# A block-diagonal inverse for each pair of heads in the RWKV-7 solving product

### What does this kernel compute?

```python
def step(S, inp):
    r_t, k_t, v_t, w_t, kk_t, a_t = inp
    sa = jnp.einsum('bhij,bhj->bhi', S, -kk_t)
    S = S * w_t[:, :, None, :] + sa[..., None] * (kk_t * a_t)[:, :, None, :] + v_t[..., None] * k_t[:, :, None, :]
    return S, jnp.einsum('bhij,bhj->bhi', S, r_t)

s_new, ys = lax.scan(step, s0.astype(f32), (tm(r_h), tm(k_h), tm(v_h), tm(w_h), tm(kk), tm(a_h)))
```

### What was edited?

`t64` grows from 64 to 128 columns per pair. The inverse of the first head of a pair goes to partitions 0 to 63 and columns 0 to 63, that of the second to partitions 64 to 127 and columns 64 to 127; the two other blocks are cleared once, before the first chunk. Each write of a part of the inverse (the left 32 columns on ScalarE, the right 32 on VectorE) becomes two writes, one of each half of the partitions. The solving product is then one 128x128 by 128x64 matmul per pair, where it was two of 64x64 by 64x64. `u0` moves to another region, since the wider `t64` takes its place, and the counts that others wait for are doubled.

```diff
-        t64 = S4.take(8, CH)
-        u0 = S4.take(8, CH)
+        t64 = S4.take(8, P)
...
         s_h = [S6.take(8, CH), s_second]
+        u0 = S6.take(8, CH)
...
-                v.wait_ge(t64_diag, NCK)
+                v.wait_ge(t64_diag, 2 * NCK)
...
-                    pool.wait_ge(t64_diag, c)
+                    pool.wait_ge(t64_diag, 2 * c)
...
-                nc.scalar.activation(t64[:, :, 0:32], pp[0][:, :, 32:CH], ACT.Copy, scale=own_half[:, 0:1]
-                                     ).then_inc(t64_diag, 1)
+                for h, p in enumerate(HEADS):
+                    nc.scalar.activation(t64[p, :, CH * h:CH * h + 32], pp[0][p, :, 32:CH], ACT.Copy,
+                                         scale=own_half[p, 0:1]).then_inc(t64_diag, 1)
...
-                nc.vector.scalar_tensor_tensor(out=t64[:, :, 32:CH], in0=pp[1][:, :, 32:CH], scalar=own_half[:, 1:2],
-                                               in1=one_bank(5, CH)[:, :, 32:CH], op0=ALU.mult, op1=ALU.add
-                                               ).then_inc(t64_off, 1)
+                for h, p in enumerate(HEADS):
+                    nc.vector.scalar_tensor_tensor(out=t64[p, :, CH * h + 32:CH * h + CH], in0=pp[1][p, :, 32:CH],
+                                                   scalar=own_half[p, 1:2], in1=one_bank(5, CH)[p, :, 32:CH],
+                                                   op0=ALU.mult, op1=ALU.add).then_inc(t64_off, 1)
...
+            for h, p in enumerate(HEADS):
+                nc.vector.memset(t64[p, :, CH * (1 - h):CH * (2 - h)], 0.0).then_inc(t64_off, 1)
             power(0, 1)
...
                 if k == 3:
-                    pe.wait_ge(t64_off, c)
+                    pe.wait_ge(t64_off, 2 + 2 * c)
...
-                pe.wait_ge(t64_diag, c + 1)
-                pe.wait_ge(t64_off, c if c == NCH else c + 1)
+                pe.wait_ge(t64_diag, 2 * c + 2)
+                pe.wait_ge(t64_off, 2 + 2 * (c if c == NCH else c + 1))
...
                 for j in range(8):
-                    for p in HEADS:
-                        m = mm(one_bank(7, CH)[p, j], t64[p, j], u0[p, j], start=True, stop=True)
+                    m = mm(one_bank(7, CH)[:, j], t64[:, j], u0[:, j], start=True, stop=True)
```

### What does the profiler show before the change?

How to read it: one execution, slowest core, us unless ns; L and a number is a source line. 1 busy time by engine, 2 the same in 40 slices (tenths; PEclk the granted TensorE clock), 3 DMA queues, 4 the chain that set the end, 5 groups by cost and what they waited for, 6 DMA issues and landing times.

```text
span 1384.1 us, 28164 instructions
## 1 busy us (share of the span) xinstructions
PE 1330.7 (96%) x12133; PEld 983.3 (71%) x12133; DVE 700.7 (51%) x1131; ACT 492.9 (36%) x797; POOL 164.3 (12%) x217
## 2 busy tenths in 40 slices
PE   5999999999999998999999999999999999998997
PEld 1788999999999997988888998844444444433443
DVE  2423234563235665565676576625455444544454
ACT  2424235545666565565654342201000100000113
POOL 2000000000012233443313001000000000000000
PEclk9999999999999999899999999999999999999999
DMA  9556533224442220000152666899999999999993
GB/s 344 183 193 220 182 82 88 77 77 139 136 130 79 62 77 25 5 4 4 54 156 86 207 187 224 320 408 408 404 428 426 427 426 427 428 426 426 427 427 150
DMA packets 132921, 310.63 MB, mean 224 GB/s; under 512 B 13314, under 2 KB 98536, under 8 KB 119864
## 3 DMA queue, kind: packets, MB, share of 16 engines
q1 hardware_dynamic: 122078, 285.86, 54.9%
q10 hardware_dynamic: 7546, 15.58, 3.1%
q0 software_dynamic: 3168, 7.33, 1.5%
HBM read 299.88 MB, written 12.79 MB: 226 GB/s over the span
## 4 chain that ended last, share of the span: by engine, by line
PE 50%; DMA 7%; DVE 1%; issue 1%; ACT 1%; SPq 0%; DVEq 0%; ACTq 0%
PE bank L3063 13%; PE bank L2880 7%; PE bank L3087 6%; DMA lower<-in_expert_w_up 4%; PE bank L3107 4%; PE bank L2910 3%; DMA upper7b<-in_expert_w_up 2%; PE bank L1800 2%; PE bank L502 2%; PE bank L3074 1%; PE bank L3037 1%; PE bank L1856 1%; PE bank L1864 1%; PE bank L2918 1%; PE bank L1798 1%
## 5 line engine op out<-in xcount | busy, mean ns | idle before, releaser
L963 PE MATMUL bank<-upper2end 128*128 128x272 f32 x3168 | 413.6, 290 | 0.2 <-DVE upper2end L1169 0.2
L963 PEld LDWEIGHTS bank<-upper2end 128*128 128x128 f32 x3168 | 400.6, 189 | 17.6 <-issue 16.5
L3063 PE MATMUL bank<-upper7b 128*64 128x512 f32 x784 | 230.7, 596 | 6.3 <-issue 3.8
L1169 DVE TENSOR_TENSOR upper2end<-upper,upper2end 128x1024 fp32r<-128x1024 f32 x66 | 84.7, 1284 | 249.4 <-ACT upper2end L722 249.2
L3063 PEld LDWEIGHTS bank<-upper7b 128*64 128x64 f32 x784 | 69.8, 137 | 115.5 <-issue 115.3
L3063 PE MATMUL bank<-lower,upper7b 128*64 128x512 f32 x240 | 108.5, 596 | 3.9 <-issue 2.4
L2748 ACT ACTIVATE lower<-bank 128x256 f32<-128x256 f32 x32 | 12.3, 384 | 274.4 <-PE bank L3074 274.4
L3087 PE MATMUL bank<-upper7b,lower 128*64 128x512 f32 x352 | 106.3, 595 | 0.9 <-DVE lower L3510 0.9
L3575 DVE TENSOR_TENSOR lower<-lower,bank 128x1024 f32<-128x1024 f32 (+1 forms) x70 | 82.8, 1215 | 46.0 <-PE bank L3107 43.4
L2880 PE MATMUL bank<-upper_r 128*128 128x272 f32 (+2 forms) x768 | 101.8, 291 | 0.0
L2880 PEld LDWEIGHTS bank<-upper_r 128*128 128x128 f32 x768 | 97.6, 188 | 2.9 <-issue 1.5
(11 more groups left out here) (451 smaller groups left out, 1877.5 us busy)
## 6 DMA issues: line engine op xcount, KB each, us to landing
upper7b<-in_expert_w_gate SPq DMA_DIRECT2D x20, 2048.0 KB, 23.1
upper7b<-in_expert_w_up SPq DMA_DIRECT2D x19, 2048.0 KB, 28.4
upper7b<-in_expert_w_down SPq DMA_DIRECT2D x19, 2048.0 KB, 24.2
upper<-in_w_in SPq DMA_DIRECT2D x66, 512.0 KB, 3.8
lower<-in_w_ada SPq DMA_DIRECT2D x23, 1024.0 KB, 6.6
lower<-in_expert_w_down SPq DMA_DIRECT2D x7, 2048.0 KB, 24.9
lower<-in_expert_w_gate SPq DMA_DIRECT2D x6, 2048.0 KB, 21.9
lower<-in_expert_w_up SPq DMA_DIRECT2D x6, 2048.0 KB, 28.5
```

The source lines that it names most:

```text
L963: m = mm(psum[s][:, c, 0:HALF], w_part[s][:, k, :], h_part[:, k, c * HALF:(c + 1) * HALF], start=k == 0 and w_part is w_high and h_part is ...
L1169: ve.tensor_tensor(w_rest[u % 2], w_slot[u % 2], w_high[u % 2].bitcast(F32), ALU.subtract).then_inc(w_split, 1)
L3063: m = nc.tensor.matmul(GU_BANK[s][64 * b:64 * b + 64, :], x_t[:, k, s * BLK:(s + 1) * BLK], w[:, k, :], start=k == 0, stop=k == KD - 1)
```

### What were the times without the change?

| | |
|---|---|
| median of 3 runs | 1382.58 us (1381.33 to 1385.95) |
| the profiled execution's own time | 1385.92 us |
| its span | 1384.1 us |
| TensorE matmul busy | 1330.7 us (96%) |
| TensorE weight load busy | 983.3 us (71%) |
| VectorE busy | 700.7 us (51%) |
| ScalarE busy | 492.9 us (36%) |
| GpSimd busy | 164.3 us (12%) |
| granted TensorE clock, mean | 0.989 |

### Did it help?

The kernel now needs 0.82% more time.

| | before | after |
|---|---|---|
| median | 1383.53 us (6 runs, 1380.18 to 1388.63) | 1395.93 us (6 runs, 1391.05 to 1402.09) |
| ratio, 95% interval | | 1.0082 (1.0055 to 1.0108) |
| span of the profiled execution | 1384.1 us | 1400.3 us |
| its granted TensorE clock, mean | 0.989 | 0.983 |
| TensorE matmul busy | 1330.7 us | 1346.3 us |

The changed kernel is slower by 0.82%, about 11 us by the ratio (12.4 us between the medians), with 144 matmul instructions fewer. The profiled execution of the changed kernel was its slowest, so its span shows more than the medians do.

A forecast was written before the change was run, and what follows sets the result against it. The prediction took TensorE to bound the eight full chunks; 1382.6 us less 0.6 us (0.07 us per chunk over nine chunks), with nothing added for writes or u0, gave 1382.0 us, range 1379.0 to 1386.0.

The forecast's parts named there:

- the price of the new instruction: Solving product on TensorE: 16 instructions at 63 ns, 1.01 us against 1.08 us, a gain of 0.07 us per chunk.
- its 17.2 us for a chunk: Recurrence, eight full chunks: the time after which a chunk repeats, put at 17.2 us.
- The strongest way to a slower kernel: Solving product: 128x128 load not hidden behind 64 columns, 105 ns, 0.6 us more per chunk, near 1388 us; chance 0.08.
- The second term that was missed: Group of 64x64 powers behind the solving product: the forecast's sum held no change for it.
- The writes off the path: Split writes on ScalarE and VectorE: 0.49 and 0.47 us more per chunk, covered by slack, about 0.7 us left.

### Why was the prediction wrong?

**The main cause.** The solving product became slower on TensorE, which bounds the recurrence. An instruction of a float32 matmul with 128 weight columns takes 121 ns here with 64 data columns and 119 ns with 32, where those with 64 weight columns for different halves of the outputs overlap and take 34 ns each. The group went from 1.08 us (32 instructions of 64x64 weights) to 1.93 us (16 of 128x128), and the group behind it (the next powers for the inverse) from 0.93 to 1.08 us: 1.00 us more work per chunk, some 8.9 us over the eight full chunks and the product of the ninth (8 x 1.00 + 0.85). The kernel became slower by a ratio of 1.0082 (1.0055 to 1.0108), 11 us of 1383.5. With the 128x128 product and whole writes it was slower by 1.0070 (1.0044 to 1.0096); with all the new writes and the product of 64x64 matmuls by 1.0015 (0.9998 to 1.0033). So the wide product is the cause. The 8.9 us are work and not yet time, and the last part of this section takes up how they come to 11 us.

**The step that failed: the price of the new instruction.** The prediction rightly saw that TensorE bounds the stretch, with 16.3 us busy of 17.0 (so with 0.7 us idle, of which it made nothing; and its 17.2 us for a chunk are 17.4 in two chunks at full clock, which changes nothing in its sum), and that the whole question was what 16 wide instructions cost against 32 narrow ones. It put them at 63 ns each, 1.01 us in all, and measured were 121 ns and 1.93 us. The 63 ns came from float32 transposes with 64x128 weights, and a transpose isn't a product. The kernel before has both with the same 64x128 weights in every chunk, transposes (L508) and products (L502); these are their weight loads (duration ns min/median/max, first and last start):

```profile
L508 PEld LDWEIGHTS bank<-lower x144: 136/138/228, 537.0 to 695.4; 64*128 64x128 f32 x144
L502 PEld LDWEIGHTS bank<-upper x288: 182/187/334, 536.4 to 695.0; 64*128 64x128 f32 x144
```

A load took 138 ns for the transpose and 187 ns for the product; those of the wide product took 192 ns. Why a transpose's load is shorter was not tested. The same trace had products with 128x128 weights too. The router's matmuls have 128x128 float32 weights and 36 data columns, one line of the groups of the kernel before (count | busy us, mean ns | idle before):

```profile
L2944 PE MATMUL bank<-lower 128*128 128x36 f32 x64 | 7.6, 275 | 0.0
```

64 instructions in 7.6 us are 119 ns each, with still fewer data columns. Sixteen of them are 1.90 us, 0.82 us more than the old group, which over nine chunks gives some 7 us and a time near 1390 us, outside the predicted range. The prediction did not use this row.

**What sets the 121 ns.** Varying one size at a time in the same place of the kernel:

| weights (rows x columns) | data columns | instructions | group us | ns each |
|---|---|---|---|---|
| 128x128 | 64 | 16 | 1.93 | 121 |
| 128x128 | 32 | 16 | 1.90 | 119 |
| 128x96 | 64 | 16 | 1.50 | 94 |
| 128x64, one half of the outputs | 64 | 16 | 1.08 | 68 |
| 128x64, both halves | 64 | 32 | 1.08 | 34 |
| 64x64, both halves | 64 | 32 | 1.08 | 34 |

Half the data change nothing to speak of; 32 weight columns fewer bring 27 ns (121 to 94 to 68), or 0.83 ns per column. The number of rows has no part in it (128x64 against 64x64). The recorded weight loads grow alike, 138, 165 and 192 ns for 64, 96 and 128 columns, so the load is what sets the pace as far as these runs can tell; no run parted the columns of weights from the rows of the output, which are the same number. A block-diagonal matrix of 128 columns loads as many columns as its two blocks, but in one row: 121 ns against 68 ns for two blocks side by side. The padding with zeros costs nothing in itself (128x64 weights, half of them zeros, took the 1.08 us of 64x64); what it costs is the overlap.

The Trainium skill has a rule for the load in "TensorE: Matmul & The Clock Gate", section "LDWEIGHTS (loading the stationary operand)": it takes its number of columns divided by 1.2 in ns, whatever the number of rows. The trace agrees with the slope: 0.83 ns per column, and next to no difference between 64 and 128 rows (135 and 138 ns a load). By that rule 128 columns are 107 ns, an estimate from that page, where the whole instruction was measured at 121 ns.

**The strongest way to a slower kernel was the right one, and too cheap.** The prediction named it as a 128x128 load that does not hide behind 64 data columns, and priced it at 105 ns an instruction, 1.7 us a group and a kernel near 1388 us, from a group with 192 data columns and 64x128 weights on alternate halves of the rows. In that group eight loads of 187 ns lay within 0.63 us, so they began 63 ns apart and ran beside each other; the sixteen of the wide product took 1.86 us and began 111 ns apart (start us, us, loads; first the kernel before, then the changed one):

```profile
616.28 0.63 PEld L502 LDWEIGHTS bank<-upper 64*128 64x128 f32 x8
```

```profile
616.05 1.86 PEld L1859 LDWEIGHTS bank<-upper 128*128 128x128 f32 x16
```

Measured were 121 ns and 1.93 us. Its chance, 0.08, was too low: the one row that spoke against it was of another kind of instruction.

**The second term that was missed.** The next group, 64x64 powers, took 0.93 us behind the narrow product and 1.08 us behind the wide one; the prediction had it unchanged. With the 128x64 matmuls in both halves it took 1.08 us too, and with the 64x64 ones put back 0.93 us. So the 0.15 us per chunk hang on the product having the same 64x64 shape as its successor. It looks like an overlap at the seam; what allows it was not separated.

**The writes off the path: right in size, near enough in effect.** The prediction said that halving the partitions saves nothing and that ScalarE and VectorE have room. The two half writes took 1.02 and 0.99 us against 0.49 and 0.47, and 0.87 us of slack was left ahead of the matmuls that read VectorE's next results. With them and the old product the kernel took 2.1 us more by the ratio, in an interval from nothing to 4.6 us. Whether they cost something small stays open.

**From 8.9 us of work to 11 us of time.** Two things lie between them. First, TensorE had some idle time in a chunk that the longer product uses up. At full clock the kernel before took 17.42 and 17.37 us from one solving product to the next, with TensorE idle for 0.56 and 0.69 us; with the 128x128 product and whole writes it took 17.84 and 17.88 us, idle for 0.05 and 0.06 us. That is some 0.5 us per chunk for 1.00 us of work. The chunks of the changed kernel were uneven, 18.62 and 17.49 us.

Second, the granted clock was lower. In stretches at half clock (1.2 instead of 2.4 GHz) groups on TensorE take nearly twice as long: one of the wide product took 3.60 us there instead of 1.93. The executions of one kernel differ by how much of such time they have. Of the kernel before, two with a mean clock of 0.987 took 1389.5 and 1389.7 us, and two with 0.993 took 1381.4 and 1381.6. The time multiplied by the mean clock differs less, 1369.1 to 1373.7 us over its 19 executions, and serves here as an estimate of the time at full clock:

| | executions | mean clock, median | time, us, median | time x clock, us, median |
|---|---|---|---|---|
| the kernel before | 19 | 0.993 | 1382.0 | 1372.2 |
| new writes, 64x64 product | 10 | 0.992 | 1384.8 | 1373.0 |
| new writes, 128x64 products | 10 | 0.992 | 1385.5 | 1373.9 |
| whole writes, 128x128 product | 4 | 0.989 | 1393.7 | 1378.5 |
| the changed kernel | 6 | 0.988 | 1395.9 | 1378.2 |

So at equal clock the changed kernel is about 6 us slower, less than the 8.9 us of work, and the rest goes with a lower clock. (The six executions of the changed kernel were not taken beside these 19; beside them six of the kernel before had a median of 1383.5 us, and their clocks, but for one of 0.989, are not on record.) The recurrence of the two profiled executions shows the lower clock too (start:end, length, busy time by engine, granted clock, DMA share, GB/s), first before, then after:

```profile
541.00:725.00 184.00, 172.24 (x4728) 158.20 (x4729) 116.41 (x249) 107.62 (x212) 61.76 (x71) 0.94 0.16 43
```

```profile
541.00:725.00 184.00, 173.12 (x4457) 160.54 (x4458) 108.97 (x238) 109.24 (x214) 61.10 (x71) 0.91 0.12 33
```

The difference of 0.03 over 184 us is worth some 5.5 us, an estimate. That the wide product brings the lower clock is likely and not shown: its ten executions had 0.983 to 0.993 and the 39 with narrow products 0.986 to 0.996, so the two overlap, and no run varied the clock by itself. The profiled execution with the 128x128 product and whole writes had 0.94 in these 184 us, as before the change.

### What carries over to other kernels?

Before joining two small float32 matmuls into one block-diagonal one, count weight columns that load one after the other, not instructions: with few data columns these set the pace, and narrow matmuls for different halves of the outputs already run beside each other. Then look at how much idle time TensorE has in the stretch, since a longer group fills that first. Price a new matmul shape from a row of the same kind, a product against a product, with the same number of weight columns and few data columns; rows of transposes have cheaper loads. If a wide tile is wanted for another reason, keep the matmul narrow in output rows: for the eight pairs, two matmuls of 128x64 weights each took 1.08 us where one of 128x128 each took 1.93 us. And compare executions at equal granted clock, since 0.001 of mean clock was worth about 1.4 us here.

### What did the runs show of the hardware?

- Two float32 matmuls over the same 128 input rows, for different halves of the outputs, overlap wholly: 32 instructions took 1.08 us, and the 16 of one half alone also took 1.08 us. With loads of 138 ns each and 34 ns from one instruction to the next, the loads overlap too, though both use all rows.
- Where weight loads of float32 matmuls do not overlap, the distance of instructions goes by the weight columns: 68, 94 and 121 ns for 64, 96 and 128 columns, with 64 data columns, and 119 ns for 128 with 32.
- A load of 64x128 weights for a float32 transpose took 138 ns, for a product 187 ns; one of 128x128 for a product took 192 ns.
- The mean granted clock differed between executions of one kernel, 0.987 to 0.995 over 19 of the kernel before, and the time with it: 1389.5 and 1389.7 us at 0.987, 1380.5 us at 0.995.
- Writes over 64 partitions took as long as over 128: 0.50 us on ScalarE (0.49 for 128) and 0.48 us on VectorE (0.47) for 256 elements per partition.
